# Layer 1 attention in steps of two heads, an earlier residual in the router, and 2 MB loads for twenty experts

## What was changed

Attention of layer 1 goes in 8 steps of two heads. The scores of a step are written to one of two pairs of banks, (0, 1) and (5, 7), and turned two steps later; values come every second step, the mixers at steps 1, 3, 5 and 9 and in bank 4 or 0 instead of bank 5. The folded Fourier part moves to bank 3. Two of the output tiles of layer 1, and of the stores of the mixed columns, change places in their order.

In the router the logits are written eight columns wide for the groups, so that no copy into a padded buffer is made, and the two halves of the tokens take their maxima and indices side by side. The counts are summed in PSUM. The places of the first eight blocks are worked out directly from expert and rank, before the places of the overflow blocks. The residual is added in quarters, three ahead of the counts and one behind, with six short extra matmuls of no use to the result. The first gate and up product waits for the first half of the gather alone.

For experts 10 to 29 the two halves of gate are one load of 2 MB into two places that lie next to each other, and so are those of up. The other loads stay at 1 MB.

```diff
-    LAST_ORDER = (4, 5, 0, 1, 6, 2, 7, 3)
+    LAST_ORDER = (4, 5, 0, 6, 1, 2, 7, 3)
...
+    def folded_bank(i, j):
+        return PS[3] if i and j else PS[7]
+
     def pe_folded(e, i, j, st):
         e.wait_ge(s_evi, 10 * i + 8 + j + 1)
+        bank = folded_bank(i, j)
         if j == 0 and st == 0:
             e.wait_ge(s_z, 3 * i + 3)
+        elif i:
+            e.wait_ge(*bank_out(1, 3))
         else:
             e.wait_ge(s_zf, folded_count(i, j, st) - 1)
         for odd in range(2):
             c = 256 * st + odd
-            last = e.matmul(PS[7][:, 256 * odd:256 * odd + 256], ZT[j][:, c:c + 255:2], CSW[:, j, :], start=True, stop=True)
+            last = e.matmul(bank[:, 256 * odd:256 * odd + 256], ZT[j][:, c:c + 255:2], CSW[:, j, :], start=True, stop=True)
...
-            e.wait_ge(s_gl, out_index(2, m - 1) + 1)
-        elif A < 2 and (m >= 2 or A == 1):
+        if A == 2:
+            e.wait_ge(*(mix_free(1, 1, 0), mix_free(1, 2, 0), (s_gl, out_index(2, 1) + 1), (s_gl, out_index(2, 2) + 1))[m])
+        elif m >= 2 or A == 1:
...
-    SCORE_BANKS = (0, 1, 7)
-    LAG = 3
-    MIX_AT = {2: 0, 6: 1, 10: 2, 17: 3}
+    SCORE_BANKS = ((0, 1), (5, 7))
+    LAG = 2
+    MIX_AT = {1: 0, 3: 1, 5: 2, 9: 3}
 
     def value_at(x):
-        return (x - 7) // 4 if 7 <= x < 20 and (x - 7) % 4 == 0 else None
-
-    def head_at(x):
-        return x // 4, x // 2 % 2, x % 2
+        return (x - 4) // 2 if 4 <= x < 11 and x % 2 == 0 else None
+
+    def score_bank(x, g):
+        return PS[SCORE_BANKS[x % 2][g]]
 
     def pe_last_scores(e, x):
-        m, a, g = head_at(x)
-        if a == 0 and g == 0:
+        m, a = x // 2, x % 2
+        if a == 0:
             e.wait_ge(s_rope, 15 + 3 * (m + 2))
-        if x >= 3:
-            e.wait_ge(s_ex, 32 + x - 2)
-        elif x == 2:
-            e.wait_ge(s_zf, 12)
+        if x >= 2:
+            e.wait_ge(s_ex, 32 + 2 * x - 2)
+        elif x == 1:
+            e.wait_ge(s_zf, 11)
+            e.wait_ge(s_rope, 30)
         else:
-            e.wait_ge(*bank_out(1, x))
-        r = slice(64 * g, 64 * g + 64)
-        e.matmul(PS[SCORE_BANKS[x % 3]][:, :], QT[r, m, 128 * a:128 * a + 128], KTr[r, :], start=True, stop=True).then_inc(s_sco, 1)
-
...
     def pe_last_turn(e, x):
-        v = 32 + x
-        e.wait_ge(s_nrm, v + 1)
-        if x < 2:
-            e.wait_ge(*bank_out(1, 2 + x))
-        else:
-            e.wait_ge(s_pt, v - 1)
-        for j in range(4):
-            last = e.transpose(PS[2 + x % 2][:, 128 * j:128 * j + 128], P1[v % 4][:, 128 * j:128 * j + 128], ident)
-        last.then_inc(s_tn, 1)
+        for g in range(2):
+            v = 32 + 2 * x + g
+            e.wait_ge(s_nrm, v + 1)
+            if x:
+                e.wait_ge(s_pt, v - 1)
+            elif g:
+                e.wait_ge(s_zf, 12)
+            else:
+                e.wait_ge(*bank_out(1, 2))
+            for j in range(4):
+                last = e.transpose(PS[2 + g][:, 128 * j:128 * j + 128], P1[v % 4][:, 128 * j:128 * j + 128], ident)
+            last.then_inc(s_tn, 1)
 
     def pe_last_attention(e):
-        for x in range(20):
-            if x < 16:
+        for x in range(11):
+            if x < 8:
                 pe_last_scores(e, x)
-            if x == 1:
+            if x == 0:
                 pe_folded(e, 1, 1, 0)
+            if LAG <= x < 8 + LAG:
+                pe_last_turn(e, x - LAG)
+            if value_at(x) is not None:
+                pe_values(e, 2, value_at(x))
             if x in MIX_AT:
                 pe_last_mixer(e, MIX_AT[x])
-            if value_at(x) is not None:
-                pe_values(e, 2, value_at(x))
-            if 3 <= x < 19:
-                pe_last_turn(e, x - LAG)
 
...
     def mix_bank(i, x, S):
-        return PS[5] if i else PS[mix_index(0, x, S) % 4]
+        if i:
+            return PS[0] if x == 3 else PS[4]
+        return PS[mix_index(0, x, S) % 4]
...
+        elif x == 1:
+            e.wait_ge(*mix_free(1, 0, 0))
+        elif x == 2:
+            e.wait_ge(s_gl, out_index(2, 0) + 1)
         else:
-            e.wait_ge(*mix_free(1, x - 1, 0))
+            e.wait_ge(s_ex, 46)
...
+    def both_load(l, k):
+
+        b, j = order[l]
+        src = w_src[j][b].rearrange("(p k) n -> p k n", k=8)
+        landed_at = d_ring[k] if k < SLOTS else d_more[k - SLOTS]
+        load = Load(k, latest[k].landed + 16, lambda e, k: e.dma_start(fm(RR[k][:, :], 8), src).then_inc(landed_at, 16))
+        load.after = max(latest[k], latest[k + 1], key=lambda x: x.used[1])
+        load.used = (X0.used, l + 3)
+        latest[k], latest[k + 1] = load, Load(k + 1, latest[k + 1].landed, None)
+        latest[k + 1].used = load.used
+        ring.loads.append(load)
+        for x in range(2):
+            X0.rooms[l + 2 * x] = (RR[k][:, 2048 * x:2048 * x + 2048], landed_at, load.landed)
...
+    PAIRS = [k for k in (0, 2, 4, 6, 8, SLOTS + 1, SLOTS + 6) if at_slot[k + 1] == at_slot[k] + 8 * KB]
+    RR = {k: at(f"RR{k}", [128, 4096], F32, at_slot[k]) for k in PAIRS}
     turn = [k for k in places if k != SLOTS + ONCE]
     for l in range(len(places), LOADS * N_EXP):
-        more_load(l, turn[(l - len(places)) % len(turn)])
+        b, j = order[l]
+        if SINGLE <= b < N_EXP - 2 and j < 4:
+            if j < 2:
+                both_load(l, min(PAIRS, key=lambda k: max(latest[k].used[1], latest[k + 1].used[1])))
+        else:
+            alone = [k for k in turn if not any(p <= k < p + 2 for p in PAIRS[:6])] if SINGLE <= b < N_EXP - 2 else turn
+            more_load(l, min(alone, key=lambda k: latest[k].used[1]))
...
+        e.wait_ge(s_fd, 6)
+        pe_busy(e, 3)
+        e.wait_ge(s_zero, 1)
+        for g in range(3):
+            pe_residual(e, g)
         pe_counts(e)
-        e.wait_ge(s_zero, 1)
-        e.wait_ge(s_rta, 8)
-        for j in range(4):
-            e.matmul(PS[j][:, :], ZERO[:, 0:128], ZERO[:, :], start=True, stop=False)
-        pe_residual(e, 0)
-
-    def pe_residual(e, h):
-
-        for k in range(4 * h, 4 * h + 4):
+        pe_residual(e, 3)
+        pe_busy(e, 3, 7)
+
+    def pe_residual(e, g):
+
+        e.wait_ge(s_rta, 2 * g + 2)
+        e.matmul(PS[g][:, :], ZERO[:, 0:128], ZERO[:, :], start=True, stop=False)
+        for k in (2 * g, 2 * g + 1):
             for a in range(2):
                 col = 256 * a + 128 * (k % 2)
-                last = e.matmul(PS[k // 2][:, col:col + 128], XT[:, k, 128 * a:128 * a + 128], ident, start=False, stop=False)
-        last.then_inc(s_rtp, 1)
+                last = e.matmul(PS[g][:, col:col + 128], XT[:, k, 128 * a:128 * a + 128], ident, start=False, stop=False)
+        if g % 2:
+            last.then_inc(s_rtp, 1)
 
     def pe_counts(e):
 
         e.wait_ge(s_cb, 2)
         e.wait_ge(s_rtd, at_step["a01"])
         both = A01[:, :, :].rearrange("p a n -> p (a n)")
-        e.matmul(PS[4][:, 0:64], CNT[:, 0, :], both, start=True, stop=True)
-        e.matmul(PS[4][:, 64:128], CNT[:, 1, :], both, start=True, stop=True).then_inc(s_cnt, 1)
+        e.matmul(PS[4][:, 0:64], CNT[:, 0, :], both, start=True, stop=False)
+        e.matmul(PS[4][:, 32:64], CNT[:, 1, :], A01[:, 0, :], start=False, stop=True)
+        e.matmul(PS[4][:, 64:96], CNT[:, 1, :], A01[:, 0, :], start=True, stop=False)
+        e.matmul(PS[4][:, 64:96], CNT[:, 1, :], A01[:, 1, :], start=False, stop=True).then_inc(s_cnt, 1)
...
         def top(src, mx, ix):
+            e.wait_ge(s_rtd, c.n)
             for a in range(2):
-                e.wait_ge(s_rtd, c.n)
                 e.max(mx[:, a, :], src[:, a, :]).then_inc(s_rtd, c.up())
-                e.wait_ge(s_rtd, c.n)
+            e.wait_ge(s_rtd, c.n)
+            for a in range(2):
                 e.max_index(ix[:, a, :].bitcast(U32), mx[:, a, :], src[:, a, :]).then_inc(s_rtd, c.up())
         e.wait_ge(s_rtp, 2)
         e.wait_ge(s_root, 1)
         for a in range(2):
-            e.scalar_tensor_tensor(LG[:, a, :], PS[6 + a][:, 0:36], RS5[:, a:a + 1], CBR[:, :], ALU.mult, ALU.add).then_inc(s_rtd, c.up())
-        e.memset(G8, -3.0e38).then_inc(s_rtd, c.up())
-        e.wait_ge(s_rtd, c.n)
-        e.tensor_copy(G8[:, :, 0:4], LG[:, :, 0:4]).then_inc(s_rtd, c.up())
-        top(G8, MX, IX)
+            e.scalar_tensor_tensor(LG[:, a, :], PS[6 + a][:, 0:40], RS5[:, a:a + 1], CBR[:, :], ALU.mult, ALU.add).then_inc(s_rtd, c.up())
+        top(LG[:, :, 0:8], MX, IX)
...
+        e.tensor_scalar(E32, IDF.rearrange("p a k -> p (a k)"), float(CAP), None, ALU.mult).then_inc(s_rtd, c.up())
         A4 = AA.rearrange("p (a k) n -> p a k n", a=2)
         e.wait_ge(s_rtd, c.n)
         e.tensor_tensor(A01[:, :, :], A4[:, :, 0, :], A4[:, :, 1, :], ALU.add).then_inc(s_rtd, c.up())
         at_step["a01"] = c.n
         e.wait_ge(s_cnt, 1)
-        e.tensor_copy(TOT, PS[4][:, 64:96]).then_inc(s_rtd, c.up())
-        e.tensor_copy(PC[:, 0:32], PS[4][:, 0:32]).then_inc(s_rtd, c.up())
```

(126 more changed lines are left out.)

8 lines of the change are left out of this document (3 added, 5 removed).

## The computation

```python
# layer 1 of the first block: 8 query heads, 2 key heads, 256 latent + 256 context keys
o = latent_attention(q, k, v, kc, vc)
mx = concatenate([o, pool_mix(zx[..., KV_END:POOL_END], w_pool[i], pool_scale[i]),
                  fourier_mix(zx[..., POOL_END:], w_four[i])], axis=-1)
x = x + ga1 * (mx @ w_out[i])
...
# mixture of experts of the second block (T = 256 tokens, 4 groups of 8 experts, top 2)
gp = softmax(h @ w_rg + b_rg); g_w, g_idx = top_k(gp, 1)
el = (h @ w_re + b_re).reshape(t, 4, 8)
el_sel = take_along_axis(el, g_idx[:, :, None], axis=1)[:, 0]
e_w, e_loc = top_k(softmax(el_sel), 2)
weights = g_w * e_w / sum(e_w, axis=-1, keepdims=True)
expert_id = g_idx * 8 + e_loc
# for each expert e and its tokens xb: w1, w3 are 1024 x 512, w2 is 512 x 1024
y = (silu(xb @ w1[e]) * (xb @ w3[e])) @ w2[e]
x = rms_norm(x + g2 * sum_of_weighted_y)
```

## The kernel as it stood

| | |
|---|---|
| median of 3 runs | 1560.25 us (1559.68 to 1561.62) |
| the profiled execution, and its span | 1558.64 us, 1556.8 us |
| TensorE matmul busy | 1381.8 us, 89% |
| VectorE busy | 715.1 us, 46% |
| ScalarE busy | 487.2 us, 31% |
| HBM read | 390.29 MB |

### Its profile

The page is one execution under the profiler, slowest core; times in us unless marked ns, Lnnn a source line. Parts: engine busy times, 40 slices in busy tenths (PEclk is TensorE's granted clock), DMA queues, the critical chain, the costliest instruction groups (busy, mean ns, idle before and its releaser), DMA issues.

```text
span 1556.8 us, 24705 instructions
## 1 busy us (share of the span) xinstructions
PE 1381.8 (89%) x10342; PEld 1045.2 (67%) x10342; DVE 715.1 (46%) x1337; ACT 487.2 (31%) x933; POOL 31.5 (2%) x29
## 2 busy tenths in 40 slices
PE   7999999999999999999999999999886766676564
PEld 4764668778777777848999999998653333343332
DVE  4546565555555655556656568676421011110101
ACT  3436433222122223455444544564310000000001
POOL 0000010000000010001000000000000000000000
PEclk9999999999999999979999999999999789787878
DMA  9728618555663662705565329335999999999996
GB/s 358 279 85 255 229 55 310 180 203 189 222 236 123 232 196 85 216 1 193 183 213 183 126 74 324 106 118 210 389 425 425 426 425 426 426 426 425 426 425 267
DMA packets 164171, 393.01 MB, mean 252 GB/s; under 512 B 11588, under 2 KB 124760, under 8 KB 134360
## 3 DMA queue, kind: packets, MB, share of 16 engines
q1 hardware_dynamic: 163336, 389.88, 66.9%
q10 hardware_dynamic: 720, 1.49, 0.3%
HBM read 390.29 MB, written 1.05 MB: 251 GB/s over the span
## 4 chain that ended last, share of the span: by engine, by line
PE 70%; DMA 24%; DVE 2%; ACT 2%; issue 1%; SPq 1%; DVEq 0%; ACTq 0%
DMA R<-in_w_dram 22%; PE ps L1003 16%; PE ps L1004 15%; PE ps L1009 15%; PE ps L3057 3%; PE ps L1031 2%; PE ps L1025 2%; PE ps L1026 2%; PE ps L632 2%; PE ps L1413 1%; PE ps L1511 1%; PE ps L1349 1%; PE ps L3107 1%; SPq L416 1%; DMA R<-in_w_in_dram 1%
## 5 line engine op out<-in xcount | busy, mean ns | idle before, releaser
L969 DVE TENSOR_TENSOR WL<-R,WH 128x1024 fp32r<-128x1024 f32 (+1 forms) x202 | 225.2, 1129 | 132.4 <-ACT WH L959 132.3
L3057 PE MATMUL ps<-R,XG 128*32 128x256 f32 x2048 | 168.8, 487 | 123.6 <-DMA R<-in_w_dram 117.7
L1003 PE MATMUL ps<-HH,WH 128*128 128x256 f32 (+2 forms) x872 | 272.3, 333 | 0.0
L1004 PE MATMUL ps<-HL,WH 128*128 128x256 f32 (+2 forms) x872 | 268.9, 330 | 0.0
L959 ACT ACTIVATE WH<-R 128x1024 fp32r<-128x1024 f32 (+1 forms) x202 | 191.2, 961 | 152.9 <-PE ps L1009 113.5
L3057 PEld LDWEIGHTS ps<-R,XG 128*32 128x32 f32 x2048 | 87.0, 135 | 200.1 <-issue 182.1
L1003 PEld LDWEIGHTS ps<-HH,WH 128*128 128x128 f32 (+1 forms) x872 | 163.5, 188 | 24.6 <-issue 4.7
L1004 PEld LDWEIGHTS ps<-HL,WH 128*128 128x128 f32 (+1 forms) x872 | 163.2, 187 | 16.3
L1009 PE MATMUL ps<-HH,WL 128*128 128x256 f32 (+2 forms) x872 | 164.7, 331 | 0.0
L1003 PE MATMUL ps<-GH,WH 128*128 128x512 f32 (+1 forms) x480 | 154.0, 339 | 1.0 <-DVE MU L1791 1.0
L1004 PE MATMUL ps<-GL,WH 128*128 128x512 f32 (+1 forms) x480 | 153.4, 339 | 0.0
(11 more groups left out here) (497 smaller groups left out, 1701.2 us busy)
## 6 DMA issues: line engine op xcount, KB each, us to landing
R<-in_w_dram SPq DMA_DIRECT2D x192, 1024.0 KB, 26.5
R<-in_w_ada_dram SPq DMA_DIRECT2D x72, 1024.0 KB, 7.1
R<-in_w_gate_up_dram SPq DMA_DIRECT2D x40, 1024.0 KB, 7.9
R<-in_w_in_dram SPq DMA_DIRECT2D x20, 1024.0 KB, 9.9
R<-in_w_down_dram SPq DMA_DIRECT2D x16, 768.0 KB, 4.3
R<-in_w_down_dram SPq DMA_DIRECT2D x16, 640.0 KB, 4.2
R<-in_w_in_dram SPq DMA_DIRECT2D x8, 512.0 KB, 7.1
R<-in_w_out_dram SPq DMA_DIRECT2D x16, 256.0 KB, 5.5
```

The lines of the kernel that those rows point to most:

```text
L969: last = e.tensor_tensor(L, w, H.bitcast(F32), ALU.subtract)
L1003: e.matmul(b[0:n, 0:N], H[:, k, 0:n], xh(k, N), start=(k == order[0]), stop=False)
L1004: e.matmul(b[0:n, 0:N], H[:, k, 0:n], xl(k, N), start=False, stop=False)
L3057: mm = e.matmul(PS[4][32 * g:32 * g + 32, 0:256], x[:, 4 * hf + k, :], w[g // 2][:, k, 256 * (g % 2):256 * (g % 2) + 256], start=(hf == 0 ...
```

## A guess before measuring

TensorE and its waits were taken to set the pace up to about 1088 us, then the 16 DMA engines at 426 GB/s. 5 + 3 + 1 = 9 us off 1560.25 gave 1551.3 us, range 1545 to 1558.

## Timing with the edit

Change in run time: -1.3%.

The kernel took 1540.86 us (median of 4 runs, 1538.52 to 1542.91) where the kernel before took 1560.93 us (4 runs): a ratio of 0.9868 with a 95% interval of 0.9852 to 0.9885, about 20.6 us or 1.3% faster. The profiled execution after took 1542.91 us, the longest of its four; the profiled one before took 1558.64 us. The two traces therefore show 15.7 us of the difference.

What follows compares the result with a forecast made beforehand.

Steps and rivals of the forecast that it cites:

- "5 us" for attention: Layer 1 attention, 660 to 705 us: 2.5 us from the wait plus 2.5 us from a shorter stretch at half clock.
- 2.5 us for the wait: Layer 1 attention: two-head steps remove TensorE's wait for the folded part before the third score, 2.5 us.
- 2.5 us for a shorter stretch at half clock: Layer 1 attention: the granted clock still falls to 0.50 but for less time, 2.5 us more.
- the case without a fall: Layer 1 attention: the clock doesn't fall at all and attention gains 8 us; if it falls as long, 1 or 2.
- Most of the router's 5 us is worth nothing; the DMA gap of 3 us counts: First gate and up, 1105.09 us: may start some 5 us earlier, but only the DMA gap's deficit counts, 3 us.
- 2 MB loads save 1 us: Loads of 20 experts: same bytes at an already filled rate, half as many packets for two thirds of them, 1 us.
- The strongest way to the other side: Expert loads and attention: paired places starve DMA about 1 us in several experts, clock falls earlier; near 1565 us; slower 0.05.

## Afterwards

### Why the prediction was wrong

The forecast was 1551.3 us, 9 us faster, with a range of 1545 to 1558: 5 us from attention, 3 from the router, 1 from the larger loads. The direction was right. The time was 1540.86 us, about 20 us faster and below the range.

**The main cause of the measured outcome is layer 1 attention.** With its part of the change alone the kernel was 13.1 us faster (10.3 to 15.9), and in the traces attention of the whole change ends 13.9 us earlier. Two causes make it up, and runs that had one without the other show each:

- The clock, 7.8 us. In attention by heads, the kernel before waited 2.46 us ahead of its third score, and a few us later the granted clock was 0.50 (1.2 GHz) in the windows from 670 to 680 us. With five useless matmuls in that wait, and the schedule otherwise as before, the clock stayed at 1.00 (2.4 GHz), and attention ended 7.8 us earlier. In two more traces of attention by heads with this wait the clock stayed low for longer, and attention took 11 us more than with the wait filled.
- The schedule of two heads, 6.0 us, and in it two scores side by side. At full clock attention by heads ended at 701.32 us and the changed one at 695.30. A score matmul uses 64 of the 128 rows; two on the two halves took 1.13 us together, one alone 1.12. With a small matmul on all rows put between the two scores of each step, the changed attention ended 7.2 us later, of which that matmul itself explains at most 2.7. That leaves 4.5 to 7.2 us to the scores themselves, a range in which the 6.0 us lie.

**The step that failed: "5 us" for attention.** It was put together from 2.5 us for the wait and 2.5 us for a shorter stretch at half clock, with 8 us as the most if the clock didn't fall. None of its terms held.

- The clock. That the wait of 2.46 us and the half clock belong together was seen, but the case taken as likeliest was a fall for a shorter time, worth 2.5 us. The clock didn't fall at all, which was worth 7.8 us; the case without a fall had 5.5 us for it beside the wait.
- The wait. Its 2.5 us did not come as a gain. TensorE was idle for 4.5 us in attention before, and for some 6 us after, most of it ahead of the transposes: the wait went and others came, 1.6 us more in all.
- The scores, a term that the sum didn't have: their time was taken as unchanged. It could be read before. In the kernel before the first two scores, issued back to back, are one timeline entry of 1.13 us with four records, and each of the others has two records and 1.12 us at full clock. Fourteen scores of 1.05 us (start to start of the next matmul) against seven pairs of 1.06 us are 7.3 us of TensorE's time.

Together 7.8 and 7.3 less 1.6 are 13.5 of the 13.9 us that the traces show. The 2.5 us taken for the wait, which did not come, hid a part of what the sum left out.

**"Most of the router's 5 us is worth nothing; the DMA gap of 3 us counts": right.** The router's part alone started the first gate and up 11.7 us after the last logit instead of 16.7, and the kernel was 2.2 us faster (0.6 to 3.9). Where the kernel before had moved 147 and 375 GB/s in two stretches of 4 us around its first gate and up, that run had 424 to 430 in each.

**"2 MB loads save 1 us": right in direction by the rate, and not settled by the time.** 426 GB/s became 428, worth 1.5 us over some 300 us; with the loads alone the kernel was 1.2 us faster, within 4.4 faster and 2.0 slower. The Trainium skill, "DMA: Bandwidth & Descriptors", under Bandwidth, has 341 GB/s for a transfer of 1 MB and 425 for 16 MB. The measurement decides: 1 MB loads that queue behind each other already ran at 426 here, and little was left for 2 MB to gain.

**The strongest way to the other side**, that the pairs of places hold loads back, DMA runs dry and the clock falls earlier in attention, did not come: DMA's share was 1.01 or 1.02 in each window of 20 us from 1080 to 1200 us and 1.01 from 1200 to 1500, and the clock was 1.00 in every window of attention.

What stays open: the three parts alone add up to 16.5 us (13.1, 2.2 and 1.2), the whole change gave 20.6 (17.9 to 23.1). The intervals are wide enough to cover the difference, and 25 runs of the kernel before lay between 1556.76 and 1563.87 us. Whether the parts help each other was not tested. In the two traces the difference is 15.7 us: 13.9 from attention, 1.6 given back to the clock in the mLSTM stage, 4.0 in the DMA stretch, and 0.6 lost behind the last load. That is less than the 20.6 us of the medians; of the three traces of attention by heads with its wait, the one compared here has the shortest attention, by 3 us, and no run tells how often each length comes.

### What to carry to other kernels

Where matmuls use half of the array's rows, issue two of them on the two halves directly behind each other (here they wrote to different PSUM banks); one matmul on all rows between them takes the overlap away. Price a wait of TensorE together with the clock behind it: 2.5 us of waiting cost 8 to 11 us more at half clock, and a few useless matmuls in the wait alone won that back. Once DMA is the limit, count only its idle time: of 5 us that the router won, about 2 reached the end.

### What the runs showed of the hardware

- The granted clock can also fall without any wait of TensorE: in the profiled execution after it was 0.72 for 5 us from 1001 us, with TensorE busy 5.00 of 5 us in that window and in those before it. The same stage had 1.00 in the profiled execution before. It cost some 1.7 us, and what set it off was not found. Of the eight kernels traced four had this fall and four had not, with the old attention and with the new. The Trainium skill, "TensorE: Matmul & The Clock Gate", Part 1, describes a clock that activity raises and idleness lowers. The fall between 665 and 670 us in the kernel before, behind 2.46 us of waiting, agrees with that. The fall at 1001 us does not, as far as a busy share with modelled matmul ends can tell, and the measurement decides.
- The same wait didn't always cost the clock. A wait of 1.12 us near the end of attention by heads stands in five traces: behind it the clock was 0.66 for one window of 5 us in two of them (the router's part alone, and nineteen added matmuls) and 1.00 in three.
- A float32 matmul of 128x256 cost 0.46 us at full clock (4.58 us for ten behind each other), and a 128x32 matmul between two others held TensorE for 0.34 us.
- With the earlier residual and the six extra matmuls in the router, which were not tried apart, the clock was 1.00 from the last logit to the first gate and up (1076 to 1088 us), where it had been 0.50 from 1092 to 1096 us. Nothing of that reached the end beyond the DMA gap.
